# Stick breaking's values as a third seven-block product, and one output slab moved ahead of two gate slabs

### What is the reference?

```python
def even_layer(x, pre_g, post_g, w_in, conv_w, b_i, b_f, hn_g, w_out):
    h = rmsnorm_2(x, pre_g)
    u = h @ w_in
    qa, ka, va, oa, za, ia, fa, qb, kb, vb, zb = split_cols(u, EVEN_SPLITS)   # widths 1024 x5, 4 x2, 1024 x4
    ...
    ha = mlstm(qa, ka, va, ig, lf)
    ha = sigmoid(oa) * ha
    ya = head_norm(ha, hn_g, A_HEADS) * silu(za)
    hb = stick_breaking(heads(qb), heads(kb), heads(vb))      # 8 heads of 128
    yb = hb * silu(zb)
    y = concatenate([ya, yb], -1) @ w_out                     # 2048 x 1024
    return x + rmsnorm_2(y, post_g)

def stick_breaking(q, k, v):          # for each block of 128 queries, against the keys up to its end
    z = einsum('bhqd,bhkd->bhqk', q_blk, k) * scale
    log_1mb = where(mask, log_sigmoid(-z), 0)
    after = cumsum(log_1mb, reverse=True) - log_1mb
    A = where(mask, exp(log_sigmoid(z) + after), 0)
    return einsum('bhqk,bhkd->bhqd', A, v)
```

### Which lines change?

`sb_v`, two slabs before (one ahead of the steps, one in them), becomes a third `Seven`, right behind `lstm_z`. ScalarE writes its results, scaled, to `sb_v` instead of to `gate_tmp`. The last three quarters of `lstm_z` are gated among the weight preparations of the new product. `sb_k` 0 now stands directly ahead of the steps. The first slab of `even_out0` goes ahead of both `sb_z` slabs, so beside the 35 steps stand 48 blocks: `sb_q` 1, `sb_k` 1, `even_out0` 0, `sb_z` 0, `sb_z` 1, `even_out0` 1. `spread` is unchanged.

```diff
-    sevens = [Seven(name, w_ab, (3 + at) * D) for at, name in enumerate(("lstm_o", "lstm_z"))]
+    sevens = [Seven(name, w_ab, at) for name, at in (("lstm_o", 3 * D), ("lstm_z", 4 * D), ("sb_v", at_b + 2 * D))]
     for half in range(2):
-        for at, name in enumerate(("sb_q", "sb_k", "sb_v")):
+        for at, name in enumerate(("sb_q", "sb_k")):
             slab(name, w_ab, at_b + at * D + half * NCOL)
             if half == at == 0:
                 slabs.extend(sevens)
+    slab("even_out0", W["w_out_ab_2"], 0)
     for i in range(2):
         slab("sb_z", w_ab, at_b + 3 * D + i * NCOL)
-        slab("even_out0", W["w_out_ab_2"], i * NCOL)
+    slab("even_out0", W["w_out_ab_2"], NCOL)
...
-        for s, kept_at in zip(sevens, (0, 14336)):
+        for s, kept_at in zip(sevens, (0, 14336, 0)):
...
                 for k in range(4):
+                    if at >= 2:
+                        wait_lo(sp, sevens[at - 2].first_of(T4) + k)
                     sp.dma_start(s.kept[:, k, :], s.sources[4 * T1 + k]).then_inc(own_loaded[k], 16)
...
-                    act.activation(gate_tmp[:, n % 4, :], src, func, scale=r_).then_inc(sem_, 1)
+                    dst = gate_tmp[:, n % 4, :] if done else sb_v[i][:, tokens, :]
+                    act.activation(dst, src, func, scale=r_).then_inc(sem_, 1)
...
+            prepared_to(v_, B11, 3)
+            gate(z_, 2, ACT.Silu, ya_ready)
+            prepared_to(v_, T1, 3)
+            gate(z_, 3, ACT.Silu, ya_ready)
+            prepared_to(v_, T2, 3)
+            b_from_a(v_)
+            prepared_to(v_, B21, 3)
+            own_from_c(v_)
+            prepared_to(v_, T3, 3)
+            prepared_to(v_, B22, 3)
+            gate(v_, 0, ACT.Copy, None)
+            prepared_to(v_, T4, 3)
+            gate(v_, 1, ACT.Copy, None)
             k0 = by_name["sb_k"][0]
             prepare(k0.first + 3)
-            gate(z_, 2, ACT.Silu, ya_ready)
+            gate(v_, 2, ACT.Copy, None)
             prepare(k0.first + 7)
-            gate(z_, 3, ACT.Silu, ya_ready)
+            gate(v_, 3, ACT.Copy, None)
...
-                    if j == s.n - 1 and s is by_name["sb_v"][1]:
-                        sb_values_copied(1)
-                    elif j == s.n - 1 and s.name == "sb_z":
+                    if j == s.n - 1 and s.name == "sb_z":
                         gates(by_name["sb_z"].index(s))
...
-            rests(z_, T4, 4)
-            for quarter in (1, 2, 3):
-                gated_quarter(z_, quarter)
+            rests(v_, B11, 3)
+            gated_quarter(z_, 1)
+            rests(v_, T1, 3)
+            gated_quarter(z_, 2)
+            rests(v_, T2, 3)
+            gated_quarter(z_, 3)
+            rests(v_, B21, 3)
+            rests(v_, T3, 3)
+            c_from_b(v_)
+            rests(v_, B22, 3)
+            rests(v_, T4, 3)
+            own_from_b(v_)
+            rests(v_, T4, 4)
...
             slab(by_name["sb_k"][0], "features", before=ya_tiles)
-            slab(by_name["sb_v"][0], "tokens")
...
-                if u % 16 == 0:
-                    pe.wait_ge(proj_free, by_name["sb_v"][half].end)
+                if u == 0:
+                    pe.wait_ge(own_out, 2 * len(sevens))
+                    pe.wait_ge(proj_free, sevens[-1].end)
```

More of the change, by code:

```diff
@@ L440, in two_blocks @@
         lstm_h, gate_tmp = view(4096, MT, D), view(16384, 4, SEQ)
-        for s, kept_at in zip(sevens, (0, 14336)):
+        for s, kept_at in zip(sevens, (0, 14336, 0)):
             s.kept, s.held, s.own = view(kept_at, 4, NCOL), view(10240, 4, NCOL), view(2048, 2, NCOL)
-        head_squares_at = (12288, 13312, 0, 1024)
+        head_squares_at = (12288, 13312, 3072, 12288)
         s_hi, s_lo = [[t[:, at:at + 2, :].rearrange("p a (b t) -> p (a b) t", t=2 * P) for t in pair for at in (0, 2)]
@@ L1375, in gate @@
                     n = n0 + m
-                    if n >= 4:
+                    if done and n >= 4:
                         act.wait_ge(done, n - 3)
-                    tokens = (0, 2, 0, 2)[quarter] + m
+                    tokens, i = (0, 2, 0, 2)[quarter] + m, (0, 1, 1, 0)[quarter]
                     r_ = (even_r, even_r_neg, even_r_neg, even_r)[quarter][:, tokens:tokens + 1]
@@ L1402, in head_squares @@
                 return ins
-            o_, z_ = sevens
+            o_, z_, v_ = sevens
             for k in range(4):
@@ L1447, in _ @@
             ahead(by_name["sb_k"][0])
-            ahead(by_name["sb_v"][0])
             def log_terms(u):
@@ L1472, in weights_copied @@
                 act.copy(sb_at[:, u % 2, 0:nk], work[:, 2, 0:nk]).then_inc(sb_at_ready, 1)
[L1474 to L1477, removed]
             def gates(i):
@@ L1487, in gates @@
                 act.preload_act_table_set("natural_log_exp_and_others")
-            sb_values_copied(0)
             act.preload_act_table_set("natural_log_exp_and_others")
```

### Where does the old version spend its time?

How to read it: one execution, slowest core, us unless ns; L and a number is a source line. 1 busy time by engine, 2 the same in 40 slices (tenths; PEclk the granted TensorE clock), 3 DMA queues, 4 the chain that set the end, 5 groups by cost and what they waited for, 6 DMA issues and landing times.

```text
span 1907.0 us, 25268 instructions
## 1 busy us (share of the span) xinstructions
PE 1894.2 (99%) x9058; PEld 1590.6 (83%) x9058; DVE 928.6 (49%) x1384; ACT 862.2 (45%) x1673; POOL 1056.1 (55%) x1297
## 2 busy tenths in 40 slices
PE   8999999999999999999999999999999999999998
PEld 7878888898888988888889888888888889888887
DVE  3431321441123397788647854874466545024652
ACT  5522443423333554554455543374456546333332
POOL 5732644443464598788745733366344465545572
PEclk9999999999999999999999999999999999999999
DMA  6341433232233432333142321663222242322331
GB/s 228 108 111 42 135 83 89 73 93 67 78 111 100 144 100 89 111 103 123 62 133 77 103 76 45 157 175 101 56 77 73 72 140 82 99 88 89 100 116 51
DMA packets 103564, 188.66 MB, mean 99 GB/s; under 512 B 10748, under 2 KB 16488, under 8 KB 103454
## 3 DMA queue, kind: packets, MB, share of 16 engines
q1 hardware_dynamic: 95380, 172.51, 30.6%
q10 hardware_dynamic: 5770, 10.49, 1.7%
q0 software_dynamic: 2304, 4.20, 1.3%
HBM read 181.12 MB, written 6.02 MB: 98 GB/s over the span
## 4 chain that ended last, share of the span: by engine, by line
PE 96%; DVE 1%; ACT 1%; DMA 0%; issue 0%; SPq 0%; POOL 0%; DVEq 0%; ACTq 0%
PE proj L2479 24%; PE proj L2480 24%; PE proj L2481 24%; PE work L2906 2%; PE work L2907 2%; PE work L2905 2%; PE work L2479 1%; PE work L2480 1%; PE proj L2628 1%; PE proj L2626 1%; PE proj L2627 1%; PE work L2481 1%; PE work L3067 1%; PE work L3048 1%; PE work L2652 1%; PE work L2855 1%
## 5 line engine op out<-in xcount | busy, mean ns | idle before, releaser
L768 POOL TENSOR_TENSOR w_lo<-w_raw,w_hi 128x256 fp32r<-128x256 f32 x1104 | 887.1, 837 | 736.4 <-ACT w_hi L834 736.0
L834 ACT CAST w_hi<-w_raw 128x512 fp32r<-128x512 f32 x568 | 334.9, 619 | 450.1 <-PE proj L2481 377.7
L2479 PE MATMUL proj<-act_hi,w_hi 128*128 128x512 f32 (+1 forms) x1312 | 495.9, 378 | 0.6 <-DVE arena L1860 0.3
L2481 PE MATMUL proj<-act_hi,w_lo 128*128 128x512 f32 (+1 forms) x1312 | 490.4, 374 | 0.0
L2480 PE MATMUL proj<-act_lo,w_hi 128*128 128x512 f32 (+1 forms) x1312 | 490.3, 374 | 0.0
L2479 PEld LDWEIGHTS proj<-act_hi,w_hi 128*128 128x128 f32 x1312 | 247.1, 188 | 45.0 <-DVE arena L1860 0.7
L2481 PEld LDWEIGHTS proj<-act_hi,w_lo 128*128 128x128 f32 x1312 | 247.0, 188 | 44.1
L2480 PEld LDWEIGHTS proj<-act_lo,w_hi 128*128 128x128 f32 x1312 | 247.2, 188 | 43.5 <-issue 0.5
L2479 PE MATMUL proj<-w_hi,act_hi 128*128 128x512 f32 x640 | 257.5, 402 | 0.1
L2481 PE MATMUL proj<-w_hi,act_lo 128*128 128x512 f32 x640 | 250.2, 391 | 0.0
L2480 PE MATMUL proj<-w_lo,act_hi 128*128 128x512 f32 x640 | 249.8, 390 | 0.0
(11 more groups left out here) (419 smaller groups left out, 2681.6 us busy)
## 6 DMA issues: line engine op xcount, KB each, us to landing
w_raw<-in_w_in SPq DMA_DIRECT2D x154, 256.0 KB, 2.7
w_raw<-in_w_in_ab SPq DMA_DIRECT2D x138, 256.0 KB, 2.7
w_raw<-in_w_mlp SPq DMA_DIRECT2D x72, 256.0 KB, 2.9
w_raw<-in_w_in_c SPq DMA_DIRECT2D x64, 256.0 KB, 2.7
arena<-in_w_mlp SPq DMA_DIRECT2D x28, 512.0 KB, 4.0
w_raw<-in_w_out_ab SPq DMA_DIRECT2D x32, 256.0 KB, 2.7
w_raw<-in_w_out_c SPq DMA_DIRECT2D x32, 256.0 KB, 2.7
w_raw<-in_w_o_gla SPq DMA_DIRECT2D x16, 256.0 KB, 2.8
```

The lines of the kernel that those rows point to most:

```text
L768: ins = pool.tensor_tensor(w_lo[:, slot, c], raw_of(b)[:, c], w_hi[:, slot, c].bitcast(F32), ALU.subtract)
L834: act.copy(w_hi[:, b % RING, :], raw_of(b)).then_inc(hi_ready, 1)
L2479: pe.matmul(out_, a_hi, b_hi, start=first, stop=False)
L2481: return pe.matmul(out_, a_lo, b_hi, start=False, stop=last)
```

### What were the times without the change?

| | before |
|---|---|
| time, median of 3 runs | 1907.04 us (1907.01 to 1908.03) |
| the profiled execution: its own time / its span | 1908.93 us / 1907.0 us |
| PE (TensorE) busy | 1894.2 us, 99% of the span |
| DVE (VectorE) busy | 928.6 us, 49% |
| ACT (ScalarE) busy | 862.2 us, 45% |
| POOL (GpSimd) busy | 1056.1 us, 55% |
| chain that ended last, PE's share | 96% |
| two weight products' lines in that chain, L2479 to L2481 | 24% each |

### What was predicted before the run?

TensorE was taken to bound the kernel: 5.5 us of matmuls saved against 9.6 us of added waits (10.9 less 1.3) made 4 us slower, halved to 2.3, giving 1909.3 us, range 1903.0 to 1913.5.

### What happened to the run time?

The kernel needs nearly the same time, 0.31% more.

The changed kernel took 1912.33 us, median of 8 runs (1910.94 to 1914.78), against 1906.87 us (1906.16 to 1908.03, 8 runs) of the kernel before: ratio 1.0031, interval 1.0021 to 1.0041. It is 5.5 us slower, though TensorE has 24 matmuls of 512 columns less to do. The forecast was 1909.3 us in a range of 1903.0 to 1913.5; "slower by over 0.2%", which came, was given 0.35, and "within 0.2%" 0.45.

What follows compares the result with a forecast made beforehand.

Steps and rivals of the forecast that it cites:

- TensorE bounds the stretch: TensorE, busy 38.20 of 38.20 us in a seven-block product and 94.55 of 95 us in the steps' second half, sets the time.
- The new product saves 5.5 us: Third seven-block product, for `sb_v`: 24 of 192 matmuls fewer at 0.227 us each, run as densely as the two before.
- Slab ends on one-block steps: In the 35 steps, 22 instead of 14 hold one block, and slab ends no longer fall on two-block steps, causing waits.
- The second key slab: `sb_k` 1 ends in step 11 (512 keys, one block); next slab after 4.6 us, bank free after 7.9: wait about 3.3.
- The first gate slab: `sb_z` 0 ends in step 23 alone; table load and first activation on ScalarE give a wait of about 1.6 us.
- The second gate slab: `sb_z` 1 ends in step 29 with the next slab's first block in the same step: wait of about 2 us.
- The scores behind the first key slab: Ahead of the steps the scores follow `sb_k` 0 at once and wait 1.1 us for its last bank.
- Pairs of one-block steps: Pairs of steps with one block each were to add perhaps 1 us.
- The first output slab: `even_out0` 0 ends in step 17 (256 keys, one block): wait of about 1.9 us.
- The waits of before, 1.3 us: TensorE's waits in the steps of the kernel before, taken as 1.3 us and subtracted from the 10.9 us of new waits.
- The sum, +9.6 against -5.5: Net new waits against saved matmuls, 4 us slower; half taken, 2.3 us slower, as waits may overlap or start earlier.
- The strongest way to the other side: Engines run ahead and hide the waits; only 5.5 us less about one remain: 1902.5 us; faster by over 0.2% given 0.20.

### Why was the prediction right, and where its sizes were off?

The main cause of the 5.5 us is where slabs end. A slab is eight blocks of twelve matmuls into four banks, and the next slab can start only when another engine has emptied the banks. With `sb_v` gone from the steps, 48 blocks instead of 56 stand beside 35 steps, and the unchanged `spread` lets slabs end on steps with one block, so the next slab arrives before its banks are empty. The 24 matmuls less give 5.5 us; the added waits take 9.5 us and the half clock behind the longest of them 1.6 us. Put on other steps, the same 48 blocks took 1905.41 us instead of 1912.33. The product itself runs without a wait, and the new order of the slabs alone, with the values left as they were, took 1907.70 us against 1906.68, no difference that can be told.

The time was right by its range, which held gain and loss alike (from 3.9 us faster to 6.6 us slower than the measured time of before); the forecast itself was 3.0 us too low.

- **TensorE bounds the stretch, so matmuls count in full, and so do waits.** Right. The three seven-block products ran in 38.2, 38.1 and 38.1 us without an idle moment, and the waits below came back in the time in full.
- **The new product saves 5.5 us.** Right: 38.1 us for the product in place of two slabs of 21.8. VectorE's heavier gating made no wait there.
- **Slab ends on one-block steps make waits.** Right, place by place. The second key slab: forecast 3.3 us, measured 3.10. The first gate slab: 1.6, measured 1.26. The second gate slab, with the next slab's block in the same step: 2, measured 1.43. The scores behind the first key slab: 1.1, measured 0.88. Pairs of one-block steps: 1, measured 1.1. The first output slab was mis-sized: 1.9, measured 0.50. There VectorE ended the terms of 256 keys 4.8 us after the scores (1450.29 to 1455.06), and TensorE came only 5 us after them, since the next scores, of 384 keys (0.81 us), and the transposes and values (1 us) stand between the step's block and the next. In all 10.9 us forecast and 8.3 us of idle time measured, which cost 10.1 us from start to start.
- **The waits of before, 1.3 us, were taken off the sum.** Wrong: in the steps of before TensorE waited once, 0.46 us, and 94.55 us busy of 95, the row that the prediction itself names for their second half, leave 0.45 us.
- **The sum, +9.6 against -5.5, was halved to +2.3 "as several of these waits may overlap or start earlier".** This is the step that failed. No two of them overlapped; all six kinds stand in the trace one behind the other. They cost 10.1 us and the one of before 0.6, so +9.5 in place of +9.6, which is close by luck: the waits were put 0.8 us too high, and what was taken off for before 0.7 us too large. The sum as it stood, 4.1 us slower, was nearer to the 5.5 measured; its half is 2.05, and the 2.3 come from no term. The chance of "slower" was set too low by the same discount.
- **The half clock was not in the sum.** The wait of 3.10 us was followed by 3.4 us at a granted clock of 0.50, which costs 1.6 us. With only the second key slab's end moved a step earlier both went, and the kernel took 1908.12 us, 4.2 less. The Trainium skill ("TensorE: Matmul & The Clock Gate", Part 1, "What's actually happening") says that the gate has the two levels 1.2 and 2.4 GHz and goes by how busy the engine has been of late; the trace agrees, 1.00 before the 3.10 us of idleness and 0.50 from one microsecond behind them.
- **The strongest way to the other side, that the engines run ahead and hide the waits, with 1902.5 us.** It did not happen, and even with the slab ends well placed the kernel stayed at 1905.41: five waits remained in the stretch, which cost 3.5 us, and one of 1.10 us behind it.
- **ScalarE's gate costs a table load before its first bank is free.** Right: in the step of the first gate slab's end the load began at 1485.54 us, took 1.28 us, the first activation began at 1486.84, and TensorE's next slab at 1487.67. The Trainium skill ("ScalarE: Activation LUTs", "What ACT_TABLE_LOAD costs") gives about 1283 ns for the load, which agrees, and about 1380 ns of drain beside it, which this trace does not show: 0.02 us lie between the end of the cast before it and the load.

The account of the stretch, from the first `lstm_o` matmul to the last values: -5.5 us of matmuls, +10.1 - 0.6 us of waits and +1.6 us of half clock make +5.6, and the stretch is 5.7 us longer. The same account (matmuls, waits by what they cost, clock) fits the other kernels to within 0.4 us: with the slab ends placed on two-block steps -2.6, measured -2.2; with one end moved +0.7, measured +1.0; with VectorE emptying the second key slab's banks ahead of its other work in that step +2.4, measured +2.5. So beyond the waits and the clock no cost of the 48 blocks is left that is above 0.4 us.

Left open: the third product with the old order of the output and gate slabs was not run, so the order's worth with 48 blocks is not known. With 56 blocks the new order brought a wait of 1.01 us behind the steps, and the time was 1907.70 against 1906.68, no difference that can be told.

### What carries over to other kernels?

When work leaves a stage that other engines' chains run beside, ask not only whether the total cover suffices but where each hand-over of banks now falls: compute the step of every slab end from the distribution, and compare the step's length with the time that the emptying engine needs. If the waits that you find lie in different steps of an in-order engine that is 99% busy, add them up and don't discount the sum. Here each wait cost 0.2 us more than the idle time shown for it, and the one of 3.1 us drew 1.6 us of half clock behind it: price such a wait with both.

### What did the runs show of the hardware that I had not expected?

A wait can cost half as much again through the clock, 1.6 us for the one of 3.10 us. In the profiles of this study the granted clock fell to 0.50, for 3.4 us, behind the wait of 3.10 us here, and near the start of the run behind a wait of 1.96 us (kernel before) and one of 2.1 us (VectorE emptying first). It did not fall directly behind waits of 1.26 and 1.43 us (the two gate slabs of the changed kernel), 1.47 us (the transposes of the kernel where VectorE empties first) and 1.66 us (near the start of the kernel before and of the one with one slab end moved). Only the 3.10 us were taken away alone, so for the other two the wait as the cause is argued and not shown. The fall at the start in the profile of before, in a window:

```profile
18.80:22.30 3.50, 3.50 (x10) 2.72 (x9) 1.29 (x2) 2.94 (x7) 0.83 (x2) 0.52 0.34 92
```

The same window of the changed kernel is at 1.00:

```profile
18.80:22.30 3.50, 3.50 (x21) 2.97 (x21) 1.29 (x2) 3.04 (x7) 1.38 (x2) 1.00 0.52 159
```

Ten instructions against twenty-one in 3.5 us. That early fall is in two of the six profiles of this study (the kernel before and the one in which VectorE empties the banks first), though nothing of the changes touches that part of the program. There the wait ahead of it was also longer, 1.96 and 2.11 us against 1.20 us or less in the other four, and together both put the later stages of these two profiles 2 to 3 us behind those of the other four. So for effects of this size a stage's own length is to be compared, not the span of one profile.
